# Normalising in the gate instead of in the probabilities, for banded and memory heads

### What is the reference?

```python
proj = jnp.einsum('bsd,de->bse', rms_norm(h, pre_norm), w_in)      # queries, keys, values, gates
# A: banded, with a sink
m = jnp.maximum(jnp.max(s, axis=-1), sink_b)
p = jnp.exp(s - m[..., None])
denom = jnp.sum(p, axis=-1) + jnp.exp(sink_b - m)
o = jnp.einsum('nbhgqk,nbkhd->nbqhgd', p, v) / denom[..., None]
# C: memory tokens
pc = jax.nn.softmax(jnp.einsum('bshd,bmhd->bhsm', qc * scale, mk), axis=-1)
oc = jnp.einsum('bhsm,bmhd->bshd', pc, mv)
y = jnp.concatenate([oa * silu(ga), ob * silu(gb), oc * silu(gc)], axis=-1)
h = h + rms_norm(jnp.einsum('bse,ed->bsd', y, w_out), post_norm)
```

### What does the change do?

For A and C the probabilities are no longer multiplied by the reciprocals. TensorE instead spreads each unit's reciprocals over 64 rows of a PSUM bank (coef column, broadcast to 64 columns, as weights, against the identity), and VectorE multiplies the gate by that bank before it multiplies the result by the bank of attention outputs. That bank is the fourth bank of scores, so A and C have three banks for scores where they had four. A's query copies, which ScalarE and VectorE made in four pieces for each phase, become one copy on GpSimd. TAIL of A and C goes from 4 to 0. B keeps its way.

```diff
@@ -1108,10 +1108,10 @@
     EARLY = 13 if kind == "B" else 1
-    COPIES = {"B": 4, "A": 4, "C": 0}[kind]
-    NS = 3 if kind == "B" else 4
-
-    TAIL = 18 if kind == "B" else 4
+    COPIES = {"B": 4, "A": 1, "C": 0}[kind]
+    NS = 3
+
+    TAIL = 18 if kind == "B" else 0
...
@@ -1282,29 +1284,21 @@
-    def copy_natural(eng, phase, slot, copy):
...
+    def natural_copies(pool):
+
+        for p in range(2 * heads):
+            pool.wait_ge(q_loaded, 32 * p + 32)
+            if p < 2:
+                pool.wait_ge(prev.scores_ready, prev.TOTAL)
+            else:
+                pool.wait_ge(scores_ready, (p - 1) * NP)
+            nc.gpsimd.tensor_copy(q[:, 1 + p % 2, :].rearrange("p (b r a) -> p b r a", r=16, a=8),
+                                  q[:, 0, :].rearrange("p (r b a) -> p b r a", r=16, a=8).bitcast(F32)).then_inc(q_copied, 1)
...
@@ -1338,17 +1332,14 @@
             for j in range(2):
                 u = FLAT[s][2 * slot + j]
-                out = ps_s[:, slot % NS, j, 2 * P - u.keys:]
+                out = ps_s[:, n % NS, j, 2 * P - u.keys:]
...
@@ -1414,7 +1405,7 @@
-            pe.wait_ge(weighted, p * NP + e + 1)
+            pe.wait_ge(weighted if kind == "B" else sums_ready, p * NP + e + 1)
...
@@ -1424,13 +1415,32 @@
+        def widen(phase, e):
+
+            if kind == "B" or e % 4 != 1:
+                return
+            p, s, c = number(phase), phase[1], e // 4
+            n = p * NC + c
+            pe.wait_ge(coef_ready, p + 1 + (kind == "A"))
+            if n:
+                pe.wait_ge(gate_scaled, n)
...
+            for i in range(4):
+                for j in range(2):
+                    u = FLAT[s][2 * (4 * c + i) + j]
+                    last = nc.tensor.matmul(place_of(ps_x[j * HD:(j + 1) * HD, :], u), coef[:, s, u.column:u.column + 1].broadcast_to([P, HD]),
+                                            ident[:], start=i == 0, stop=i == 3, skip_group_check=True)
+            last.then_inc(widened, 1)
...
@@ -1534,10 +1544,12 @@
         def scale(phase, e):
+            if kind != "B":
+                return
...
@@ -1551,9 +1563,6 @@
-            if kind == "A":
-                copy_natural(dve, phase, slot, lambda p, g: nc.vector.tensor_copy(
-                    *natural_part(p, 2 + g)).then_inc(q_copied, 1))
...
@@ -1577,25 +1586,38 @@
+        def scale_gate(phase, e):
+
+            if kind == "B" or e % 4 != 2:
+                return
+            h, s = phase
+            n = number(phase) * NC + e // 4
+            dve.wait_ge(widened, n + 1)
+            dve.wait_ge(gate_loaded[s], 32 * h + 32)
+            of, by = views(ps_x, s, e // 4)
+            nc.vector.tensor_tensor(by, of, by, ALU.mult).then_inc(gate_scaled, 1)
+
         def finish_bank(phase, d, c):
...
             dve.wait_ge(values_done, p * NP + d + 1)
-            dve.wait_ge(gate_loaded[s], 32 * h + 32)
...
             else:
+                dve.wait_ge(gate_scaled, n + 1)
+                bank, by = views(ps_o[:, (MERGED + c) % 2, :], s, c)
                 nc.vector.tensor_tensor(by, bank, by, ALU.mult).then_inc(bank_read, 1)
...
@@ -1658,9 +1680,6 @@
         def copy_queries(phase, slot):
-            if kind == "A":
-                copy_natural(act, phase, slot, lambda p, g: nc.scalar.activation(
-                    *natural_part(p, g), ACT.Copy).then_inc(q_copied, 1))
...
@@ -1750,6 +1769,7 @@
                 if slot.before and slot.before[1] % 2:
                     for x, e in (slot.two_before, slot.before):
                         x.parts.times_values(x.phase, e)
+                    x.parts.widen(x.phase, e)
...
@@ -1762,6 +1782,9 @@
                 if a:
                     a.parts.copy_queries(a.phase, i)
+                if slot.before:
+                    x, e = slot.before
+                    x.parts.scale_gate(x.phase, e)
...
@@ -1927,6 +1950,7 @@
+                A.natural_copies(pool)
                 for n in range(4):
                     pool.wait_ge(A.done_sem, (9 + n) * NC)
                     load_sum(n)
```

More of the change, by code:

```diff
@@ L1159, in head_group @@
     scores_ready, max_ready, sums_ready = sem("scores_ready"), sem("max_ready"), sem("sums_ready")
-    weighted, turned, turned_copied = sem("weighted"), sem("turned"), sem("turned_copied")
+    weighted = sem("weighted") if kind == "B" else None
+    turned, turned_copied = sem("turned"), sem("turned_copied")
     values_done = sem("values_done")
@@ L1163, in head_group @@
     coef_ready = sem("coef_ready")
-    step, exps_ready = sem("step"), sem("exps_ready")
+    widened, gate_scaled = (sem("widened"), sem("gate_scaled")) if kind != "B" else (None, None)
+    step, exps_ready = (sem("step"), sem("exps_ready")) if kind != "C" else (None, None)
     if kind == "B":
@@ L1302, in natural_piece @@
                 by_residue(q[:, 0, :])[:, :, 32 * g:32 * g + 32].rearrange("p r (b a) -> p b r a", a=8))
-    def natural_part(p, g):
-        return (q[:, 1 + p % 2, g * CHUNK:(g + 1) * CHUNK].rearrange("p (b r a) -> p b r a", r=16, a=8),
-                by_residue(q[:, 0, :])[:, :, 32 * g:32 * g + 32].rearrange("p r (b a) -> p b r a", a=8).bitcast(F32))
     def tensor_parts(pe):
@@ L1340, in scores @@
             if prev and isinstance(h, int) and h + s == 0 and slot < NS:
[L1341 to L1344, removed]
+                pe.wait_ge(prev.max_ready, prev.TOTAL - prev.NS + 1 + slot)
             ge(pe, max_ready, n - NS + 1)
@@ L1426, in turn @@
             last.then_inc(turned, 1)
-        return named(scores=scores, exchange=exchange, turn=turn, times_values=times_values)
+        def widen(phase, e):
[6 more added lines that the diff above has]
+                pe.wait_ge(gate_scaled, n)
+            elif prev.kind == "B":
+                pe.wait_ge(prev.coef_ready, prev.phases)
+            else:
+                pe.wait_ge(prev.gate_scaled, prev.phases * NC)
+            for i in range(4):
[4 more added lines that the diff above has]
+            last.then_inc(widened, 1)
+        return named(scores=scores, exchange=exchange, turn=turn, widen=widen, times_values=times_values)
     def vector_parts(dve):
@@ L1432, in vector_parts @@
             dve.wait_ge(coef_ready, 1)
-        C1 = 1 if kind == "A" else 0
         def scores(phase, slot):
@@ L1455, in scores @@
                 last = nc.vector.tensor_tensor_reduce(
-                    out=probs[:, s, 2 * slot + j, a:], in0=ps_s[:, slot % NS, j, a:], in1=masks[u.kind][:, a:],
+                    out=probs[:, s, 2 * slot + j, a:], in0=ps_s[:, n % NS, j, a:], in1=masks[u.kind][:, a:],
                     scale=-SCALE, scalar=start, op0=ALU.add, op1=ALU.min,
@@ L1539, in scale @@
             if e == 0:
-                dve.wait_ge(coef_ready, p + 1 + C1)
+                dve.wait_ge(coef_ready, p + 1)
             for j in range(2):
@@ L1578, in add_far, with views @@
             return last
+        def views(bank, s, c):
+            if kind == "C":
+                return bank, gate[:, s, c * CHUNK:(c + 1) * CHUNK]
+            by = gate[:, s, :].rearrange("p (r a) -> p r a", a=HD)[:, :, 32 * c:32 * c + 32]
+            return bank.rearrange("p (u r a) -> p u r a", u=4, a=32), by.rearrange("p (u r) a -> p u r a", u=4)
+        def scale_gate(phase, e):
[7 more added lines that the diff above has]
+            nc.vector.tensor_tensor(by, of, by, ALU.mult).then_inc(gate_scaled, 1)
         def finish_bank(phase, d, c):
@@ L1609, in gated @@
             nc.vector.tensor_tensor(by, summed.rearrange("p u (r a) -> p u r a", a=32), by, ALU.mult).then_inc(y_ready, 1)
-        return named(scores=scores, exchange=exchange if kind == "B" else inverse, scale=scale, finish=finish, finish_rest=finish_rest, gated=gated, copy_queries=copy_queries)
+        return named(scores=scores, exchange=exchange if kind == "B" else inverse, scale=scale, scale_gate=scale_gate, finish=finish, finish_rest=finish_rest, gated=gated, copy_queries=copy_queries)
     def scalar_parts(act):
@@ L1678, in head_group @@
         kind=kind, heads=heads, phases=2 * heads, NP=NP, NS=NS, TAIL=TAIL, EARLY=EARLY, TOTAL=TOTAL,
-        scores_ready=scores_ready, values_done=values_done, max_ready=max_ready, turned=turned,
+        gate_scaled=gate_scaled, scores_ready=scores_ready, values_done=values_done, max_ready=max_ready, turned=turned,
         turned_copied=turned_copied, bank_read=bank_read, coef_ready=coef_ready, done_sem=done_sem, y_stored=y_stored,
-        q_copied=q_copied, copied_by=copied_by, natural_copied=natural_copied,
+        natural_copies=natural_copies, q_copied=q_copied, copied_by=copied_by, natural_copied=natural_copied,
         loads=loads, tensor_parts=tensor_parts, vector_parts=vector_parts, scalar_parts=scalar_parts)
```

### Where does the old version spend its time?

How to read it: one execution, slowest core, us unless ns; L and a number is a source line. 1 busy time by engine, 2 the same in 40 slices (tenths; PEclk the granted TensorE clock), 3 DMA queues, 4 the chain that set the end, 5 groups by cost and what they waited for, 6 DMA issues and landing times. The chain is left out here.

```text
span 2163.3 us, 39340 instructions
## 1 busy us (share of the span) xinstructions
PE 2054.7 (95%) x12892; PEld 1717.7 (79%) x12892; DVE 1557.3 (72%) x4410; ACT 1351.1 (62%) x3520; POOL 114.9 (5%) x116
## 2 busy tenths in 40 slices
PE   5999899999999999999899999999899998999998
PEld 4787678888888888888777887888778887788886
DVE  6564674546664574446588989989799997888887
ACT  6454454544555464343699979989689998533333
POOL 1232310000000000002000000000000000000000
PEclk7999999999999999999799989989999999999999
DMA  4477576777577657589778676686869996245543
GB/s 157 144 243 217 170 240 179 221 242 218 154 225 223 219 182 244 199 276 273 179 147 157 133 142 135 131 166 121 166 149 214 232 270 179 98 158 175 174 158 113
DMA packets 351737, 401.40 MB, mean 186 GB/s; under 512 B 105617, under 2 KB 255249, under 8 KB 346689
## 3 DMA queue, kind: packets, MB, share of 16 engines
q1 hardware_dynamic: 343120, 364.80, 61.5%
q0 software_dynamic: 8432, 34.30, 5.1%
HBM read 255.62 MB, written 143.39 MB: 184 GB/s over the span
## 5 line engine op out<-in xcount | busy, mean ns | idle before, releaser
L854 PE MATMUL p_ps<-p_u_hi,p_w_hi 128*128 128x512 f32 x1344 | 534.7, 398 | 25.8 <-DVE p_p_c L739 10.6
L856 PE MATMUL p_ps<-p_u_hi,p_w_lo 128*128 128x512 f32 x1344 | 526.8, 392 | 0.0
L855 PE MATMUL p_ps<-p_u_lo,p_w_hi 128*128 128x512 f32 x1344 | 526.2, 392 | 0.0
L570 DVE TENSOR_TENSOR p_w_lo<-p_w_raw,p_w_hi 128x512 fp32r<-128x512 f32 x336 | 245.7, 732 | 331.4 <-ACT p_w_hi L423 329.8
L1621 ACT ACTIVATE probs<-probs,a_stat 128x256 f32<-128x256 f32 (+1 forms) x896 | 433.7, 489 | 49.2 <-DVE a_stat L1455 45.8
L423 ACT ACTIVATE p_w_hi<-p_w_raw 128x512 fp32r<-128x512 f32 x336 | 210.7, 628 | 331.7 <-PE p_ps L856 303.7
L854 PEld LDWEIGHTS p_ps<-p_u_hi,p_w_hi 128*128 128x128 f32 x1344 | 254.1, 189 | 86.1 <-DVE p_u_lo L577 12.0
L856 PEld LDWEIGHTS p_ps<-p_u_hi,p_w_lo 128*128 128x128 f32 x1344 | 254.0, 189 | 54.5
L1455 DVE CUSTOM_DVE_ANT_0 probs<-a_ps_s,fixed 128x256 f32<-128x256 f32 (+1 forms) x704 | 251.6, 396 | 63.2 <-PE a_ps_s L1354 61.9
L855 PEld LDWEIGHTS p_ps<-p_u_lo,p_w_hi 128*128 128x128 f32 x1344 | 254.4, 189 | 50.7
L1408 PE MATMUL a_ps_o<-a_pT,a_v 128*64 128x128 f32 x3320 | 256.7, 285 | 22.8 <-ACT a_pT L1645 21.5
(11 more groups left out here) (202 smaller groups left out, 2756.5 us busy)
## 6 DMA issues: line engine op xcount, KB each, us to landing
p_w_raw<-in_w_in SPq DMA_DIRECT2D x156, 256.0 KB, 3.6
p_w_raw<-scratch_w_s SPq DMA_DIRECT2D x144, 256.0 KB, 3.7
scratch_qk_hi<-p_out_a SPq DMA_DIRECT2D x80, 256.0 KB, 4.1
scratch_qk_lo<-p_out_b SPq DMA_DIRECT2D x80, 256.0 KB, 4.2
a_v<-scratch_v SPq DMA_DIRECT2D x40, 512.0 KB, 7.6
scratch_gate<-p_out_a SPq DMA_DIRECT2D x64, 256.0 KB, 3.9
scratch_v<-p_out_a SPq DMA_DIRECT2D x256, 64.0 KB, 2.3
a_gate<-scratch_gate SPq DMA_DIRECT2D x64, 256.0 KB, 5.9
```

Source lines behind the costliest of these rows:

```text
L570: nc.vector.tensor_tensor(w_lo[:, m % 3, :, :], w_raw[:, entry(j, g), :, :], w_hi[:, m % 3, :, :].bitcast(F32), ALU.subtract).then_inc(w_l ...
L854: nc.tensor.matmul(bank, hi, u_hi[j][:, k, :], start=j < 2 and k == 0, stop=False, skip_group_check=True)
L855: nc.tensor.matmul(bank, hi, u_lo[j][:, k, :], start=False, stop=False, skip_group_check=True)
L856: last = nc.tensor.matmul(bank, lo, u_hi[j][:, k, :], start=False, stop=k == KH - 1, skip_group_check=True)
```

### How fast was the old version?

| what | value |
|---|---|
| median of three runs | 2164.6 us |
| span of the profiled execution | 2163.3 us |
| PE busy over the span | 2054.7 us (95%) |
| DVE busy over the span | 1557.3 us (72%) |
| ACT busy over the span | 1351.1 us (62%) |
| POOL busy over the span | 114.9 us (5%) |
| idle of POOL before the loads of L1927 | 34.5 us |

### What was expected?

TensorE, with next to no slack, was to bound A and C at 1.42 + 0.26 = 1.68 us a pair, up to 1.74 with waits. A +5, C +14 and the shorter lag -4 gave +15 us: 2179 us, range 2164 to 2194.

### What happened to the run time?

New time over old: 1.0145, so slower.

The changed kernel takes 2195.6 us (median of four runs, 2194.8 to 2198.0) against 2164.5 us before on the same chip. The ratio is 1.0145, 95% interval 1.0130 to 1.0159: 31 us slower, twice the 15 us that were forecast and outside the range that ended at 2194.

A forecast was written before the change was run, and what follows sets the result against it.

The forecast's parts named there:

- the one for A: A's 96 pairs: from 1.65 to about 1.70 us a pair with the spreading on TensorE, +5 us.
- the one for the shorter lag: At the change from B to A and at C's end: moves work and removes none, -4 us.
- What a spread costs: TensorE in A and C: eight matmuls in four pairs, 1.02 us, so 0.26 us a pair, 41 us over 160 pairs.
- TensorE itself needs some 1.42 us a pair: From C: two pairs take TensorE 3.04 us, of which small waits are about 0.2 us.
- the forecast figure: C's 64 pairs: from 1.48 to about 1.70 us a pair, +14 us.
- the terms for A and C: Slower pairs from spreading on TensorE: +5 us in A and +14 us in C.
- neither would set the rate: VectorE falls to about 1.1 us a pair and ScalarE to 1.5, so neither limits any longer.
- ScalarE's 0.15 us a pair: In A, time taken from ScalarE in each pair: a quarter of a 617 ns copy twice.
- The copies were said to stay hidden: The copies on GpSimd have a whole phase each, so they add no time.
- The way to the other side: TensorE's gaps take the matmuls, A runs at 1.50 us a pair (-14 us), C stays; about 2150 us; faster: chance 0.10.

### Why was the prediction wrong by half of the loss?

**The main cause.** The change makes the kernel 31 us slower mainly because it puts 320 spreading matmuls on TensorE, which already set the rate of the memory heads (C) and had only 0.13 us of slack in 1.70 us a pair in the banded ones (A). The shorter lag adds some 5 us. Taken out alone, the spreading matmuls give back 24 us (2195.6 to 2171.6 us), made twice they cost 26 more (2221.8 us), and added to a kernel that does not use them they cost 23 (2168.0 to 2191.0 us). The prediction named this cause and the side on which the time ends. Two terms of its sum were mis-sized, the one for A (+5, measured about +9) and the one for the shorter lag (-4, measured about +5), and the time came out 1.6 us above its range.

**What a spread costs.** It was priced from the values' matmuls, 16 recorded instructions in 1.02 us for four pairs, 0.26 us a pair and 41 us over 160 pairs. It measured 0.98 us by starts. Since the values ahead of a spread take 0.93 us, where ahead of scores they take 1.02, it adds 0.88 us net, 0.22 us a pair and 35 us over 160 pairs. That term was a little high.

**The first step that failed: "TensorE itself needs some 1.42 us a pair".** Two pairs of C took 3.04 us, and some 0.2 us of this was taken for waits that would go when VectorE and ScalarE were relieved. They did not go: after the change two pairs of C take 3.04 us as before, though now ScalarE waits for TensorE (35 us in 49 places between 1560 and 1860 us). Part of it are gaps of 0.17 us in the weight loads (PEld), one ahead of the values and one ahead of the scores that follow the values or a spread, put down to "issue" or to another engine. From the kernel before, in C:

```profile
1771.86 0.85 PEld L1408 LDWEIGHTS a_ps_o<-a_pT,a_v 128*64 128x64 f32 x16 [0.17 <-ACT a_pT L1645]
1772.88 0.19 PEld L1353 LDWEIGHTS a_ps_s<-a_v,q 128*128 128x128 f32 x1 [0.17 <-issue]
```

From the kernel after, where a spread that follows values has no such gap ahead of it:

```profile
1768.96 0.85 PEld L1399 LDWEIGHTS a_ps_o<-a_pT,a_v 128*64 128x64 f32 x16 [0.17 <-ACT a_pT L1667]
1769.98 0.19 PEld L1344 LDWEIGHTS a_ps_s<-a_v,q 128*128 128x128 f32 x1 [0.17 <-issue]
...
1774.12 0.91 PEld L1435 LDWEIGHTS a_ps_s<-fixed,a_coef 128*64 128x64 f32 x16
```

TensorE's own need was 1.52 us a pair in C. In A it was 1.57, as two pairs take 3.14 us after the change. With the spread of 0.22 that makes 1.74 in C and 1.79 in A, where 1.68 to 1.70 was said for both, and the phases show just these two rates. The rates before the change had been read too fast as well, from counts in one window: C ran at 1.52 and not at 1.48, A at 1.70 and not at 1.65. In C the two errors cancel. It had no slack, so it rose by the whole 0.22 us, 14 us over 64 pairs, which is the forecast figure by luck. In A only 1.70 - 1.57 = 0.13 us a pair was slack, so it rose by 0.09 instead of 0.05, 9 us over 96 pairs instead of 5. At the old lag the runs agree: with the gate scaled and the lag put back the kernel took 2190.8 us, 25 above the 2165.7 of the kernel before beside it, where the terms for A and C had 19. Its trace is 9.0 us longer than the one before from A's first phase to C's first reciprocal, and 14.9 us longer from there to the last matmuls of the attention stage.

**The second, and the larger: the shorter lag was counted as -4 us.** It costs some 5. With spreading the kernel took 2190.8 us at the old lag of twelve pairs and 2195.6 at the new one of eight, which the times alone do not separate. With nothing spread it took 2160.2 and 2171.6 us, intervals apart. The prediction said that the lag moves work and removes none, and expected a saving both where B gives way to A and at C's end. The traces with spreading show the saving at C's end, 5.0 us. Where B gives way to A they show a cost instead: up to C's first reciprocal the kernel with the new lag takes 5.6 us more, which fits work that only comes earlier. These two cancel. What is left is C, where a phase takes 14.70 us and not 13.93, 5.4 us over seven phases. With the short lag the gate of a phase is scaled soon after the gate of two phases earlier has been stored out of the same place, so its load lands late: 11.1 us of VectorE's waits in six places, all in C, none at the old lag with spreading. Without spreading some loads are late at either lag, with waits of 11.6 us at the old one and 18.3 at the new. That the late loads are the whole of these 5.4 us is argued from the traces; a kernel with a third place for the gate, which would show it, wasn't tried. With this term at +5 instead of -4 and A's at 9 instead of 5 the sum comes to about 2192 us, 3 us short of the measured time.

**VectorE and ScalarE.** The prediction said that neither would set the rate after the change; VectorE at 13 to 14 and ScalarE at 17.4 of 20 us in A show it. ScalarE's 0.15 us a pair is right as two copies of 617 ns over eight pairs, and not as a quarter of one twice. What the relief brought was small: without spreading, taking VectorE's 320 multiplications away brought 8 us (2168.0 to 2160.2 us), all engines having run within a tenth of one another in A, though in a kernel whose VectorE also waits 11.6 us for late loads of the gate. With spreading it brought nothing that the times show (2191.0 and 2190.8 us).

**The copies on GpSimd and three score banks.** The copies were said to stay hidden, and the sum had no term for the banks. With both kept and the rest of the change undone the kernel took 2168.0 us, ratio 1.0008 (0.9988 to 1.0028), so together they cost 6 us at most. In that trace the copies do hold VectorE up (below), without a loss that the times can show.

**The way to the other side.** It had TensorE take the matmuls into its gaps, for 2150 us. Even with no spreading at all the best kernel took 2160.2 us. Gaps of that size are not there: in C TensorE had none that closed, and in A 0.13 us a pair, 12 us in all.

The Trainium skill, in "Perfetto Trace Analysis", Identifying the Most-Contended Engine, says that the busy share of matmuls is a poor measure of how near TensorE is to its limit, and that the share of time in weight loads is a better one. This case's trace agrees: PE is shown 20.00 of 20 us busy both in C before and in A after, while PEld stands at 17.8 and 18.1 there, and falls to 17.0 where C has real gaps.

### What carries over to other kernels?

Before work is moved from a relieved engine to another, take the receiver's need by starts over a full period, and count small regular gaps as part of the need unless a run shows that they close. Take the rate before the change over whole phases too, and not from the count in one window: here both were off, and in one of two groups the errors only happened to cancel. Relief on an engine that is not alone at the limit is worth only the distance to the next one (8 us for 320 multiplications of some 0.3 us), and work added to the engine at the limit costs its net time less the slack that was there (23 to 31 us, by the pair of kernels compared, for 35 us of matmuls). A shorter lag between two stages gave back at the end (5.0 us) about what it cost at the start (5.6 us), and it also shortened the time that a buffer's store and reload had. So count the slots between the last use and the next before counting what the drain saves.

### What did the runs show of the hardware?

A copy of two columns on VectorE can stand behind a whole copy on GpSimd. In the kernel that scales the probabilities and copies the queries on GpSimd, the timelines of POOL and DVE have:

```profile
1614.62 2.05 POOL L1295 CAST q<-q 128x2048 fp32r<-128x2048 f32 x1 [11.27 <-DMA q<-scratch_qk_lo]
...
1614.83 1.86 DVE L1456 COPY a_sink_now<-fixed 128x2 f32<-128x2 f32 x1
...
1630.93 0.15 DVE L1456 COPY a_sink_now<-fixed 128x2 f32<-128x2 f32 x1
```

The copy of 128x2 takes 0.15 us alone and 1.86 us here, and both instructions end within 0.02 us of each other (1616.67 and 1616.69). In the changed kernel the same copy meets the last part of GpSimd's in most phases, and its median is 463 ns against 164 before. VectorE's multiplication of the probabilities is held up as well. Two of them take 2.32 us here where two take 0.61 us elsewhere, and they end 0.14 us behind the copy on GpSimd that starts at 1628.97 us and takes 1.90:

```profile
1628.69 2.32 DVE L1553 TENSOR_SCALAR probs<-probs,a_coef 128x256 f32<-128x256 f32 x2
```

VectorE's mask operation, which reads PSUM and SBUF, did not notice: in the changed kernel its longest took 487 ns, as before. "SBUF — State Buffer" of the Trainium skill, Who interferes with whom, says that VectorE's copies can enter a mode in which they contend with GpSimd for a pair of ports, and that the second to issue is blocked until the first has finished; the trace agrees, with 1.86 us for 0.15.
